# A decoder block with attention and a recurrent branch: the last pair's end spread over the steps, VectorE's reads put slots later, three buffers of taps, and a tail shared with ScalarE and GpSimd

### Which function is being tuned?

```python
proj = x @ W_in + b_in                 # q/k/v of 3 head groups, gates, u
# branch A: three groups of dilated sliding-window attention, (window, dilation) = (128,1), (512,4), (2048,16),
#           rotary q and k; groups combined by their softmax denominators
attn = sum over groups / sum of denominators        # per head
y_a  = (attn * silu(g_attn)) @ w_attn_proj
# branch B: causal conv of 4 taps, then h_t = a_t h_{t-1} + u_t with a, u from block-diagonal gates
y_b  = (h * silu(g_lru)) @ w_lru_proj
merged = sigmoid(gA) * y_a + sigmoid(gB) * y_b
out    = merged @ w_out + b_out
x      = layer_norm(alpha * x + out)   # x: 4 x 4096 x 1024, float32
```

### What was edited?

The quarters of `fin` stand at steps 6, 9, 12 and 15 instead of 3, 4, 5 and 6, and `y` waits for the quarter that it reads. VectorE's v read-out is done one slot later, and its gate product (`silu`) two slots later, in the list of things due that held only the rotary before. The taps of the last tiles of the second half go to three buffers in turn, two of them in the mask's place. The residual rows 12 to 15 get places of their own (in `As` and `Ms`), are loaded after the last gate, and their residuals are computed before the tail. For tiles 11, 12 and 13 ScalarE scales and GpSimd adds the shift, which VectorE did in one instruction.

```diff
-        if 3 <= s < 7:
-            ev.append((b + 1.9, ("fin", s - 3)))
+        if s in (6, 9, 12, 15):
+            ev.append((b + 1.9, ("fin", s // 3 - 2)))
...
-                ev += [(b1 + 0.54, ("bn", o // 2)), (b1 + 1.35, ("res", o // 2 + 1)), (b2 + 1.3, ("nrm", o // 2))]
+                ev += [(b1 + 0.54, ("bn", o // 2)), (b2 + 1.3, ("nrm", o // 2))]
+                if o < 22:
+                    ev.append((b1 + 1.35, ("res", o // 2 + 1)))
+        if t >= 25 and t % 2:
+            ev.append((b2 + 1.32, ("res", 12 + (t - 25) // 2)))
...
-        if tt < 15:
-            ev.append((b + 1, ("res", tt + 1)))
...
+        DGS = [DG, CB[:, B_MASK:B_MASK + 512], CB[:, B_MASK + 512:B_MASK + 1024]]
+        dg_of = lambda t: DGS[0 if t < 35 else (t - 34) % 3]
+        dg_was = lambda t: t - 1 if t < 35 else t - 3 if t > 36 else None
...
+        SHARED = (11, 12, 13)
+        def row_of(tt):
+            return row[tt % NROW] if tt < 12 else (As, As, Ms, Ms)[tt - 12][:, 1024 * (tt % 2):1024 * (tt % 2) + 1024]
...
+        def done_norm(tt):
+            return (s_yp, tt - 10) if tt in SHARED else (s_yo, tt + 1 if tt < 11 else tt - 2)
...
+                if tt == 6:
+                    sp.wait_ge(s_hg, 32)
+                    for last in range(12, 16):
+                        sp.dma_start(out=row_of(last), in_=xres_d[last]).then_inc(d_last[last - 12], 16)
...
-                        pe.wait_ge(s_fin, 48)
+                    if t % 8 == 0:
+                        pe.wait_ge(s_fin, 36 + 3 * (t // 8) + 3)
...
+                elif kind == "nrm" and e[1] in SHARED:
+                    x = row_of(e[1])
+                    act.wait_ge(s_rs, e[1] + 1)
+                    act.wait_ge(s_yg, e[1] + 1)
+                    act.activation(out=x, in_=x, func=AF.Identity, scale=mv[e[1] % 2][:, 3:4]).then_inc(s_ysc, 1)
...
             def normalise(tt):
...
                 dve.scalar_tensor_tensor(out=x, in0=x, scalar=m[:, 0:1], in1=bcb[1], op0=ALU.subtract, op1=ALU.mult).then_inc(s_yg, 1)
+                if tt in SHARED:
+                    return
...
                 elif kind == "v":
...
+                    pend.append((n + 1, read_v, (n, src, e[1], e[3], e[4])))
                 elif kind == "s":
...
                     ev += 1
...
+                    pend.append((n + LAG, silu, (ev, e[1], e[3])))
...
                 if kind in PEKINDS:
-                    while pend and n - pend[0][0] >= LAG:
-                        rotary(*pend.pop(0)[1])
                     if kind in "kq":
-                        pend.append((n, (rope, e[1], kind, e[3], e[4], e[5])))
+                        pend.append((n + LAG, rotary, (rope, e[1], kind, e[3], e[4], e[5])))
                         rope += 1
                         ev += 1
+                    for due in [p for p in pend if p[0] <= n]:
+                        pend.remove(due)
+                        due[1](*due[2])
...
                 if kind == "dp":
                     ch = chan(e[1])[0]
-                    pool.wait_ge(s_pj, pj("c", e[1] - 1))
+                    was = dg_was(e[1])
+                    if was is None:
+                        pool.wait_ge(s_S, 96)
+                    else:
+                        pool.wait_ge(s_pj, pj("c", was))
...
+                elif kind == "nrm" and e[1] in SHARED:
+                    x = row_of(e[1])
+                    pool.wait_ge(s_ysc, e[1] - 10)
+                    pool.wait_ge(d_bc[2], 16)
+                    pool.tensor_tensor(out=x, in0=x, in1=bcb[2], op=ALU.add).then_inc(s_yp, 1)
-                elif kind == "g" and others < 20:
+                elif kind == "g" and others < (16 if e[1] < 43 else 20):
```

More of the change, by code:

```diff
@@ L410, in build @@
         d_y = [sem("d_y%d" % i) for i in range(NROW)]
+        d_last = [sem("d_last%d" % i) for i in range(4)]
+        s_ysc = sem("s_ysc")
+        s_yp = sem("s_yp")
         s_xb = sem("s_xb")
@@ L508, in sp_program @@
             for tt in range(16):
-                sp.wait_ge(s_yo, tt + 1)
-                sp.dma_start(out=y_d[tt], in_=row[tt % NROW]).then_inc(d_y[tt % NROW], 16)
-                if tt + NROW < 16:
+                sp.wait_ge(*done_norm(tt))
+                sp.dma_start(out=y_d[tt], in_=row_of(tt)).then_inc(d_y[tt % NROW], 16)
+                if tt + NROW < 12:
                     sp.wait_ge(d_y[tt % NROW], 16 * (tt // NROW + 1))
                     sp.dma_start(out=row[tt % NROW], in_=xres_d[tt + NROW]).then_inc(d_row[tt % NROW], 16)
+                if tt == 6:
+                    sp.wait_ge(s_hg, 32)
+                    for last in range(12, 16):
+                        sp.dma_start(out=row_of(last), in_=xres_d[last]).then_inc(d_last[last - 12], 16)
             for i in range(NROW):
@@ L672, in pe_program @@
                     for tap in range(4):
-                        ins = pe.matmul(bank, lhsT=DG[:, 128 * tap:128 * tap + 128],
+                        ins = pe.matmul(bank, lhsT=dg_of(t)[:, 128 * tap:128 * tap + 128],
                                         rhs=Us[:, u_at(t) - 3 + tap:u_at(t) - 3 + tap + 512], start=(tap == 0), stop=(tap == 3))
@@ L861, in dve_program @@
             dve.wait_ge(s_const, NCONST)
-            n = rope = sg = ev = vs = 0
+            n = rope = ev = 0
             pend = []
@@ L910, in finish, with read_v, silu @@
                                          op1=ALU.mult).then_inc(s_fin, 1)
-            def residual(tt):
-                x = row[tt % NROW]
-                dve.wait_ge(d_row[tt % NROW], 16 * (tt // NROW + 1))
+            def read_v(n, src, u, tile, cols):
+                dve.wait_ge(s_pj, n)
+                dve.wait_ge(d_vb, 16 * (u + 1))
+                if u >= 2:
+                    dve.wait_ge(s_pv, 8 * (u - 1))
+                d = DILS[u % 3]
+                dst = VH[u % 3][:, 128 * tile:128 * tile + 128 * cols] if tile < d else VM[u % 2][:, 128 * (tile - d):128 * (tile - d) + 128 * cols]
+                dve.tensor_tensor(out=dst.rearrange("p (a c) -> p a c", c=128), in0=src[:, 0:128 * cols].rearrange("p (a c) -> p a c", c=128),
+                                  in1=vb.unsqueeze(1).to_broadcast([128, cols, 128]), op=ALU.add).then_inc(s_vk, 1)
+            def silu(ev, u, tile):
+                sl = slice(512 * (tile - 4), 512 * (tile - 4) + 512)
+                dve.wait_ge(s_sgz, 4 * (u // 3) + tile - 3)
+                dve.wait_ge(s_ev, ev)
+                dve.scalar_tensor_tensor(out=AGv[:, u // 3, sl], in0=sgt[:], scalar=1.0, in1=sgz[:], op0=ALU.add,
+                                         op1=ALU.mult).then_inc(s_sg, 1)
+            def residual(tt):
+                x = row_of(tt)
+                if tt < 12:
+                    dve.wait_ge(d_row[tt % NROW], 16 * (tt // NROW + 1))
+                else:
+                    dve.wait_ge(d_last[tt - 12], 16)
                 dve.wait_ge(d_bc[0], 16)
@@ L918, in moments @@
             def moments(tt):
-                x, st_, m = row[tt % NROW], stats[tt % 2], mv[tt % 2]
+                x, st_, m = row_of(tt), stats[tt % 2], mv[tt % 2]
                 for hf in range(2):
@@ L930, in normalise @@
             def normalise(tt):
-                x, m = row[tt % NROW], mv[tt % 2]
+                x, m = row_of(tt), mv[tt % 2]
                 dve.wait_ge(s_ysum, 2 * tt + 2)
@@ L957, in dve_program @@
                 elif kind == "v":
[L958 to L967, removed]
+                    pend.append((n + 1, read_v, (n, src, e[1], e[3], e[4])))
                 elif kind == "s":
-                    sl = slice(512 * (e[3] - 4), 512 * (e[3] - 4) + 512)
-                    dve.wait_ge(s_sgz, sg + 1)
                     ev += 1
[L972 to L975, removed]
+                    pend.append((n + LAG, silu, (ev, e[1], e[3])))
                 elif kind == "dg":
@@ L1085, in dve_program @@
                     tt, hf = e[1] // 2, e[1] % 2
-                    x = row[tt % NROW][:, 512 * hf:512 * hf + 512]
+                    x = row_of(tt)[:, 512 * hf:512 * hf + 512]
                     at = [n_ for n_, e_ in enumerate(SLOTS) if e_ == ("o", e[1])][0]
@@ L1149, in pool_program @@
                     ch = chan(e[1])[0]
-                    pool.wait_ge(s_pj, pj("c", e[1] - 1))
+                    was = dg_was(e[1])
+                    if was is None:
+                        pool.wait_ge(s_S, 96)
+                    else:
+                        pool.wait_ge(s_pj, pj("c", was))
                     for tap in range(4):
-                        pool.tensor_scalar(out=DG[:, 128 * tap:128 * tap + 128], in0=ident, scalar1=col(C_CW + ch * 4 + tap),
+                        pool.tensor_scalar(out=dg_of(e[1])[:, 128 * tap:128 * tap + 128], in0=ident, scalar1=col(C_CW + ch * 4 + tap),
                                            scalar2=None, op0=ALU.mult).then_inc(s_dp, 1)
@@ L1158, in pool_program @@
                     if tt >= 2:
-                        pool.wait_ge(s_yo, tt - 1)
```

(6 more changed lines are left out.)

### What did one profiled run look like?

One profiled execution on the slowest core, in us unless ns is written; L12 is line 12 of the kernel. 1 busy time (PEld: TensorE's weight loads), 2 busy tenths in 40 slices (PEclk: granted clock), 3 DMA queues, 4 the chain that ended last, 5 costly groups with the idle time before them and its releaser, 6 DMA issues.

```text
span 1204.1 us, 24929 instructions; the slowest of 8 cores (1193.5 to 1204.1 us)
## 1 busy us (share of the span) xinstructions
PE 1078.2 (90%) x7712; PEld 550.9 (46%) x7712; DVE 832.3 (69%) x1118; ACT 573.4 (48%) x764; POOL 400.6 (33%) x513
## 2 busy tenths in 40 slices
PE   2879999889999889899899897678999999999992
PEld 1536564545555445464554653223444443444441
DVE  0434747886765884846886847876676777789678
ACT  1234547475556555546567354566546434451110
POOL 2234312232313122303143233676444444422201
PEclk9889999999999899899999988899999999999997
DMA  9979423433523334413344233998766565766723
GB/s 155 185 172 199 147 47 87 93 111 89 155 57 80 85 88 106 137 29 95 81 108 119 76 50 95 165 167 137 105 100 101 81 132 109 134 120 140 148 80 122
DMA packets 79567, 135.08 MB, mean 112 GB/s; under 512 B 10192, under 2 KB 41040, under 8 KB 79440
## 3 DMA queue, kind: packets, MB, share of 16 engines
q0 software_dynamic: 42448, 62.75, 34.6%
q1 hardware_dynamic: 36992, 70.74, 18.4%
HBM read 172.46 MB, written 8.39 MB: 150 GB/s over the span
## 4 chain that ended last, share of the span: by engine, by line
PE 67%; DVE 12%; DMA 8%; issue 8%; ACT 3%; POOL 2%; SPq 1%; DVEq 1%; POOLq 0%; ACTq 0%
PE pA L529 14%; PE pSS L529 8%; PE pT L529 7%; PE pB L529 5%; PE pY L698 4%; PE pA L639 4%; DMA s_wbf<-s_arena 4%; DMA s_XT<-xT 3%; PE pSS L562 3%; PE pB L707 3%; DVE s_arena L904 3%; PE pB L639 2%; PE pX L688 2%; PE pA L673 2%; PE pX L595 2%
## 5 line engine op out<-in xcount | busy, mean ns | idle before, releaser
L1180 POOL TENSOR_TENSOR s_arena<-s_arena 128x512 f32<-128x512 bf16 (+1 forms) x120 | 156.2, 1302 | 414.4 <-ACT s_arena L771 251.4
L529 PE MATMUL pA<-s_XT,s_wbf 128*128 128x512 bf16 (+1 forms) x992 | 238.4, 388 | 34.8 <-DMA s_XT<-xT 25.0
L1114 POOL DMA_DIRECT2D s_wbf<-win x176 | 96.3, 549 | 228.8 <-PE pA L529 76.1
L529 PEld LDWEIGHTS pA<-s_XT,s_wbf 128*128 128x128 bf16 x992 | 96.4, 101 | 158.3 <-issue 57.9
L874 DVE TENSOR_TENSOR s_arena<-s_wbf,s_arena 128x512 f32<-128x512 bf16 (+1 forms) x120 | 90.9, 757 | 86.7 <-DMA s_wbf<-s_arena 83.8
L745 ACT ACTIVATE s_arena<-pSS 128x1024 bf16<-128x1024 f32 x96 | 98.3, 1024 | 94.3 <-PE pSS L575 94.2
L887 DVE TENSOR_TENSOR s_arena<-s_arena 128x512 bf16<-128x512 f32 (+1 forms) x120 | 107.1, 893 | 20.2 <-DVE s_arena L874 17.8
L529 PE MATMUL pSS<-s_XT,s_wbf 128*128 128x512 bf16 x512 | 120.0, 380 | 0.0
L529 PE MATMUL pT<-s_XT,s_wbf 128*128 128x512 bf16 x456 | 111.4, 388 | 2.2 <-DVE s_arena L1063 2.1
L529 PE MATMUL pB<-s_XT,s_wbf 128*128 128x512 bf16 x408 | 100.9, 392 | 5.6 <-DVE s_arena L965 3.1
L1152 POOL TENSOR_SCALAR s_arena<-s_CB,s_cst 128x128 bf16<-128x128 bf16 x128 | 93.0, 740 | 25.2 <-PE pB L673 18.7
(11 more groups left out here) (159 smaller groups left out, 1846.6 us busy)
## 6 DMA issues: line engine op xcount, KB each, us to landing
s_wbf<-win POOLq DMA_DIRECT2D x176, 256.0 KB, 4.6
s_arena<-tab SPq DMA_DIRECT2D x68, 512.0 KB, 4.2
s_wbf<-s_arena SPq DMA_DIRECT2D x232, 64.0 KB, 2.2
s_XT<-xT POOLq DMA_DIRECT2D x8, 1024.0 KB, 15.7
s_arena<-xres SPq DMA_DIRECT2D x16, 512.0 KB, 4.1
y<-s_arena SPq DMA_DIRECT2D x16, 512.0 KB, 2.9
s_arena<-bd POOLq DMA_DIRECT2D x40, 64.0 KB, 4.4
s_XT<-wlp POOLq DMA_DIRECT2D x8, 256.0 KB, 7.6
```

The costliest lines, as they stand in the source:

```text
L529: ins = pe.matmul(dst, lhsT=w[:, 128 * kc:128 * kc + 128], rhs=mov(kc), start=(kc == 0), stop=(kc == 7))
L1114: pool.dma_start(out=wbf[b], in_=win_d[key[0]]).then_inc(d_w[b], 16)
L1180: pool.tensor_tensor(out=t1[rope % NT1][:, 0:cols], in0=kn[rope % NKN][:, 0:cols], in1=TB[p % NTB][:, c0:c0 + cols], op=ALU.mult).then_inc ...
```

### What were the times without the change?

| what | value |
|---|---|
| time, median of 3 runs | 1204.8 us (1204.5 to 1207.91) |
| profiled execution, its own time | 1205.66 us |
| its span on the slowest core (core 3) | 1204.1 us |
| busy: TensorE, VectorE, ScalarE, GpSimd | 1078.2, 832.3, 573.4, 400.6 us |
| TensorE waits for VectorE's v read-out (L965), 0 to 690 us | 9.4 + 3.2 + 3.1 + 2.7 + 2.0 + 0.2 us |
| TensorE waits for the taps (L1152), 690 to 960 us, and after | 2.8 + 2.7 + 1.7 us, and 4.5 + 2.5 us |

### Did it help?

Run time went up by 2.1%.

| what | before | changed |
|---|---|---|
| time, median of 4 runs | 1205.12 us (1204.5 to 1207.91) | 1229.38 us (1227.29 to 1238.03) |
| ratio, 95% interval | | 1.0208 (1.0178 to 1.0237) |
| profiled execution, its own time | 1205.66 us | 1227.29 us |
| its span on the slowest core | 1204.1 us (core 3) | 1225.7 us (core 5) |
| TensorE's waits for the v read-out, 0 to 690 or 700 us, slowest core | 20.6 us | 43.2 us |

The kernel became 24 us slower. Medians in this document are of all runs, and ratios leave out the runs in which the cores of one die had a lower clock and took some per cent longer. Where the time went, the starts of VectorE's 64 scans tell, since the scans come in the same order in every kernel. Each row is the mean of the eight cores' profiled executions, in us from the start of the span; the last four rows belong to the experiments.

What follows compares the result with a forecast made beforehand. The prediction took TensorE to bound the kernel nearly throughout, except between 700 and 850 us and in the last 30 us, where VectorE does. Gains of 5 + 5 + 3 + 4 + 5 = 22 us gave 1204.8 to 1183 us, range 1168 to 1197.

Steps and rivals of the forecast that it cites:

- the term for the attention stage: Before 690 us: TensorE waits only some 25 us for VectorE, mostly for the v read-out; 4 us gained.
- The strongest way to the slower side: Scan and gate chain: three quarters land whole, 15 us, only the tail's 5 us return, 1215 us; slower by over 0.3%: 0.07.
- terms of 5 + 5 us for the quarters: Between 700 and 850 us: 5 us gained for the fourth quarter, 5 us for idle time and clock.
- The taps: Where steps are short, before 960 us: three buffers cut TensorE's 7.2 us of waits for taps, 3 us gained.
- The late waits staying: TensorE's later 7.0 us of waits for taps stay, since the moments' power stands ahead on GpSimd.
- The tail: Last 30 us: VectorE loses some 8 us of work, GpSimd can hold up the last two tiles; 5 us gained.

### Why was the prediction wrong?

**The main cause** of the 24 us is the v read-out, VectorE's copy of the v projection out of its PSUM bank, done one slot later. With this move alone in the kernel before, the time rose by a ratio of 1.0223, from 1204.4 to 1231.3 us; with this move alone taken out of the changed kernel, it fell back to 1203.6 us, a ratio of 0.9995. The changed list does what is due in the order in which it was put on it, so the read-out came behind the rotaries (the products that turn k and q by position) of the k and q slots before it, and behind the other work of its new slot. TensorE's waits for this read-out went from 20.6 to 43.2 us up to 700 us (slowest core; mean of the cores 20.6 to 40.8), and at the last scan of the first half VectorE was 22.9 us late. That the later read-out costs the time is shown both ways; how its cost parts is shown only in part. With the read-out one slot late but ahead of the rotary due at that slot, the kernel took 1220.6 us (ratio 1.0141 against 1.0208), so that rotary accounts for about a third, and the rest stays open between the rotary of the slot before and the slot's other work.

**The step that failed** is the term for the attention stage, a gain of 4 us. The prediction read there that VectorE idles 66.0 us ahead of the gate product, and that TensorE waits some 25 us for VectorE, "mostly for the v read-out, which now comes later still". It named the row that decided the outcome, and that the read-out moves to the worse side, and put no price on it. Measured, this move alone cost some 27 us (ratio 1.0223). The idle time of 66.0 us did not lie where TensorE waits. In the longest of these waits VectorE was late after a quarter of a pair's end and had no idle time to give: two rotaries ahead of the read-out took 3.13 us, and the wait grew from 6.23 to 9.35 us. In another, of 5.2 us, VectorE itself stood 2.8 us for a rotary's DMA with the read-out behind it.

**The gate product** done two slots later gained nothing. Put back to its own slot in the changed kernel, it left the time at 1230.9 us (ratio 1.0215, against 1.0208 with it moved). Moved, VectorE's idle time ahead of it was 23.0 us, where the kernel before has 66.0 us and the kernel with it put back 68.8 us; but VectorE's idle time ahead of the rotary's swapped half was 128.6 us, where these have 86.7 and 100.8 us.

**The strongest way to the slower side** was put in the wrong place. The prediction saw it in three of the last pair's four quarters (reciprocal and two products each) landing in the scan and gate steps, at a cost of 15 us. They did land there: spread, they let the second half's first scan start 7.4 us earlier, and 2.2 us were left of that eight scans on and 1.4 us at the last. With the quarters put back in the changed kernel without the late read-out, the time was 1203.1 us against 1203.6 us with them spread. So the prediction's terms of 5 + 5 us for the quarters were worth no more than 1.4 us, and the loss of 15 us did not come either.

**The taps**, in three buffers from the fourth tile of the second half on, were to bring 3 us. TensorE's waits for them on the slowest core were 7.2 us before 960 us and 7.0 us after in the kernel before; in the changed kernel they are 5.8 us and 9.7 us. That is no early gain: a wait of 2.7 us that began at 947 us before begins at 970 us in the later kernel, and the sum went from 14.2 to 15.5 us. The late waits staying was right, and the 3 us are not in these waits; no run had the taps alone.

**The tail** was to bring 5 us. From the last scan to VectorE's end it brought 103.7 - 98.6 = 5.1 us. (TensorE was done 21.5 us before the end in the kernel before, not 30 us as the prediction has it.) Most of it did not reach the time, because every core of the kernels with the changed tail lasts 6.6 us beyond that end instead of 3.1 us, so 3.5 of the 5.1 us went at the close. The queue of SyncE there, in the kernel before and in the changed one (who waited for whom, us, times, longest):

```profile
SPq L515 <- DMA y<-s_arena: 2.3, 1, 2.3
SPq L1187 <- PEq L1187: 0.2, 1, 0.2
```

```profile
SPq L1235 <- PEq L1235: 3.4, 1, 3.4
SPq L538 <- DMA y<-s_arena: 2.3, 1, 2.3
```

The last store lands in the same 2.3 us; then the end of the block is reached 3.2 us later. The rows name TensorE's queue, but what came last was GpSimd's: its last DRAIN took 4.40 us before and 9.55 us changed (ns min/median/max, first and last start us):

```profile
L1187 POOLq DRAIN  x1: 4401/4401/4401, 1197.8 to 1197.8; - x1
```

```profile
L1235 POOLq DRAIN  x1: 9546/9546/9546, 1215.9 to 1215.9; - x1
```

Before, it ends 1.25 us after VectorE's end, and SyncE with the last store comes last, 2.9 us after it. Changed, SyncE is through 3.2 to 3.4 us after VectorE's end, and the DRAIN ends 6.4 us after it. So it is on every core of the kernels with the changed tail and of those without. In the last 4 us one packet of instructions is moved and nothing else, as the DMA shows (the changed kernel with the read-out put back, core 3):

```profile
DMA packets 1, 0.01 MB, mean 2 GB/s; under 512 B 0, under 2 KB 0, under 8 KB 0
...
q14 instruction: 1, 0.01, 0.5%
```

That this fetch is what lengthens GpSimd's DRAIN is an inference and stays open. Three further waits on TensorE, added to the kernel before, did not bring the longer close (3.1 us), and taking the quarters' three waits out of the kernel with the changed tail did not remove it (6.6 us). The Trainium skill's page "Runtime: NRT & Kernel Launch", in "Instruction fetch mechanics", says that a taken branch to a page that isn't loaded waits for its fetch; the rows at the close are drains and semaphores and show no branch, so no run here shows that this is the case.

### What carries over to other kernels?

Before moving a read-out of PSUM later in an engine's order, look whether that engine has idle time at the very place. Where it was late here, the instructions put ahead of the read-out were added in full to TensorE's wait for the bank (3.13 us of rotaries, 6.23 to 9.35 us). Before work of one kind joins a list of things due, ask what else is due at the same slot and what that waits for: here a read-out stood behind a product that waited 2.8 us for a DMA. Idle time summed over a stage doesn't say that it lies where it is needed; read the idle time and the wait that it should shorten at the same microsecond.

### What did the runs show of the hardware?

The close of the program is not a constant. It took 3.1 us beyond VectorE's last instruction on all eight cores of three kernels and 6.6 us on all eight of five others, with less than 0.1 us of spread within each kind. In the longer ones GpSimd's last DRAIN took 9.55 us and was the last to be done, in the others 4.40 us; why it takes longer stays open.

VectorE's first half of the normalisation (128x1024, float32) took 2.27 us while GpSimd added 128x1024 float32 beside it, and 1.28 us otherwise. The Trainium skill's page "SBUF — State Buffer", in "Who interferes with whom", says that an instruction of VectorE with two inputs in SBUF contends with a GpSimd instruction that reads it; the trace agrees, with 1.0 us for each of the two tiles where the two met.

The granted clock is lower after the longer waits shown above. In the changed kernel (core 5) it was 1.00 from 449.90 to 451.80 us, where 32 matmuls of the v projection took 1.95 us, and 0.50, the lower of TensorE's two levels, from 464.90 to 468.40 us, after TensorE had stood for 9.35 us: there 32 such matmuls took 3.57 us. In the kernel before it was 0.50 too after the wait of 6.23 us (3.58 us).
